# Expert weights fetched in 256 KB pieces, four at a time

## The diff under test

The transfers of experts 1 to 31 are cut. Gate and up become 16 pieces of 128 rows by 512 columns (256 KB), alternately of gate and of up, in the order in which TensorE uses the rows; down becomes 8 pieces of 128 rows by 512 columns, so its rows are fetched as halves of 2 KB. Each buffer has four semaphores, one for each piece in flight: SyncE issues piece i only when piece i-4 of the same matrices has landed. TensorE still waits for the whole of gate and up, or of down, before its first matmul on them, now on four semaphores. The order in which SyncE fetches the matrices, the buffers, the waits for free buffers and the weights of expert 0 are as they were.

```diff
@@ -54,6 +54,7 @@
 BUCKETS = 32
 BITS = 31
 FREE = 2
+GU_PIECES, D_PIECES, IN_FLIGHT = 16, 8, 4
 NEAR = 132
 SHARE = 2
 MINE = GROUP - SHARE
@@ -3066,10 +3067,18 @@
         names = ("xgF_in", "xF_ok", "began", "guF_ok", "sgF_ok", "hidF_ok", "hF_t", "hF_ok", "yF_ok", "yF_cp", "yF_st",
                  "xgS_in", "xS_ok", "guS_ok", "sgS_ok", "hidS_ok", "hS_t", "hS_ok", "yS_ok", "yS_cp", "yS_st", "go")
         sm = {n: a.sem(n) for n in names}
-        gu_in = [keep["ew_gu_in"], a.sem("gu_in1"), a.sem("gu_in2")]
-        d_in = [keep["ew_d_in"], a.sem("d_in")]
+        gu_in = [[a.sem(f"gu_in{n}{i}") for i in range(IN_FLIGHT)] for n in range(3)]
+        d_in = [[a.sem(f"d_in{n}{i}") for i in range(IN_FLIGHT)] for n in range(2)]
         block = a.block()
         quarters = io["xn2"].rearrange("r (q c) -> (r q) c", q=4)
+
+        def gu_before(e):
+
+            return 16 * GU_PIECES // IN_FLIGHT * (e // 3 - (e % 3 == 0))
+
+        def d_before(e):
+
+            return 16 * D_PIECES // IN_FLIGHT * (e // 2 - (e % 2 == 0))
 
         def first_small(eng, e):
 
@@ -3083,14 +3092,24 @@
         @block.sync
         def _(sp):
             def gate_up(e):
+                buf, landed, had = wgu[e % 3], gu_in[e % 3], gu_before(e)
                 if e >= 3:
                     sp.wait_ge(sm["began"], e - 1)
-                load_gate_up(sp, io, wgu[e % 3], e, gu_in[e % 3])
+                for i in range(GU_PIECES):
+                    name, k = ("w_gate", "w_up")[i % 2], i // 2
+                    if i >= IN_FLIGHT:
+                        sp.wait_ge(landed[i % IN_FLIGHT], had + 16 * (i // IN_FLIGHT))
+                    sp.dma_start(buf[:, k, i % 2, :], io[name][0, e, P * k:P * k + P, :]).then_inc(landed[i % IN_FLIGHT], 16)
 
             def down(e):
+                buf, landed, had = wd[e % 2], d_in[e % 2], d_before(e)
                 if e >= 2:
                     sp.wait_ge(sm["hF_t"], e)
-                load_down(sp, io, wd[e % 2], e, d_in[e % 2])
+                for i in range(D_PIECES):
+                    k, half = i // 2, 512 * (i % 2)
+                    if i >= IN_FLIGHT:
+                        sp.wait_ge(landed[i % IN_FLIGHT], had + 16 * (i // IN_FLIGHT))
+                    sp.dma_start(buf[:, k, half:half + 512], io["w_down"][0, e, P * k:P * k + P, half:half + 512]).then_inc(landed[i % IN_FLIGHT], 16)
 
             gate_up(1)
             down(1)
@@ -3212,7 +3231,11 @@
             ident = keep["ident"]
 
             def gate_up(e):
-                pe.wait_ge(gu_in[e % 3], 32 * (e // 3 + 1))
+                if e == 0:
+                    pe.wait_ge(keep["ew_gu_in"], 32)
+                else:
+                    for landed in gu_in[e % 3]:
+                        pe.wait_ge(landed, gu_before(e + 3))
                 pe.wait_ge(sm["xF_ok"], e + 1)
                 for k in range(KD):
                     for t in range(2):
@@ -3229,7 +3252,11 @@
                 mm.then_inc(sm["hF_t"], 1)
 
             def down(e):
-                pe.wait_ge(d_in[e % 2], 16 * (e // 2 + 1))
+                if e == 0:
+                    pe.wait_ge(keep["ew_d_in"], 16)
+                else:
+                    for landed in d_in[e % 2]:
+                        pe.wait_ge(landed, d_before(e + 2))
                 pe.wait_ge(sm["hF_ok"], e + 1)
                 if e:
                     pe.wait_ge(sm["yF_cp"], e)
```

## What the kernel has to compute

```python
hdn = jax.nn.silu(xb @ w_gate[e]) * (xb @ w_up[e])   # xb: the rows routed to e
y   = hdn @ w_down[e]
```

## Where the time went without the edit

| | before |
| --- | --- |
| time, median of 3 runs | 3210.26 us (3207.26 to 3219.04) |
| the profiled execution: its time | 3217.16 us |
| the profiled execution: its span | 3215.4 us |
| mean granted TensorE clock, as a share of 2.4 GHz | 0.908 |
| TensorE matmuls busy over the span | 2631.3 us (82%) |
| VectorE busy | 1601.5 us (50%) |
| ScalarE busy | 1121.0 us (35%) |
| GpSimd busy | 758.7 us (24%) |
| moved by DMA over the span | 464.44 MB, mean 144 GB/s |

### Profiler output for the unedited kernel

How to read it: one execution, slowest core, us unless ns; L and a number is a source line. 1 busy time by engine, 2 the same in 40 slices (tenths; PEclk the granted TensorE clock), 3 DMA queues, 4 the chain that set the end, 5 groups by cost and what they waited for, 6 DMA issues and landing times. The chain is left out here.

```text
span 3215.4 us, 53466 instructions
## 1 busy us (share of the span) xinstructions
PE 2631.3 (82%) x19445; PEld 1376.4 (43%) x19445; DVE 1601.5 (50%) x3928; ACT 1121.0 (35%) x2199; POOL 758.7 (24%) x905
## 2 busy tenths in 40 slices
PE   7998996885965767777996779995999999999960
PEld 3444443342642334554665544552444444444430
DVE  1147477686966689888884425565111111111126
ACT  1123263465644579874664310100111111111112
POOL 1314122031340333223333300000211121112125
PEclk9999998997977779988998889997999999999985
DMA  6010101011441323100005835541878768786648
GB/s 217 21 60 22 67 13 43 29 36 50 132 135 48 104 100 107 54 31 11 21 14 181 261 116 194 179 146 67 319 299 303 263 241 298 291 309 254 254 149 336
DMA packets 246941, 464.44 MB, mean 144 GB/s; under 512 B 38782, under 2 KB 105584, under 8 KB 246720
## 3 DMA queue, kind: packets, MB, share of 16 engines
q1 hardware_dynamic: 202028, 346.51, 30.3%
q0 software_dynamic: 26960, 86.99, 8.4%
q10 hardware_dynamic: 17732, 28.05, 2.4%
HBM read 365.98 MB, written 95.48 MB: 144 GB/s over the span
## 5 line engine op out<-in xcount | busy, mean ns | idle before, releaser
L791 PE MATMUL pj_cm<-pj_xT,pj_w 128*64 128x512 f32 (+1 forms) x1216 | 398.1, 603 | 8.0 <-ACT pj_xst L689 5.4
L791 PEld LDWEIGHTS pj_cm<-pj_xT,pj_w 128*64 128x64 f32 (+1 forms) x1216 | 154.0, 164 | 244.5 <-issue 231.9
L3193 DVE TENSOR_TENSOR ex_hidS<-ex_sgS,ex_pguS 128x128 f32<-128x128 f32 x85 | 24.5, 288 | 461.6 <-ACT ex_sgS L3137 461.6
L2280 PE MATMUL ap_SB<-keep_kT,ap_qs 64*128 64x512 f32 (+3 forms) x640 | 166.3, 625 | 52.2 <-DVE ap_m L2206 44.2
L2028 ACT ACTIVATE ap_PT<-ap_TB 128x512 f32<-128x512 f32 (+3 forms) x320 | 154.7, 529 | 149.2 <-PE ap_TB L2292 148.3
L2292 PE MATMUL ap_TB<-keep_const,ap_L 128*128 128x128 f32 x1088 | 170.6, 300 | 41.2 <-ACT ap_PT L2028 38.9
L2292 PEld LDWEIGHTS ap_TB<-keep_const,ap_L 128*128 128x128 f32 x1088 | 126.5, 150 | 147.5 <-issue 57.8
L2303 PE MATMUL ap_OB<-ap_PT,keep_V 128*64 128x128 f32 x2176 | 153.9, 302 | 42.2 <-ACT ap_PT L2028 42.2
L715 ACT ACTIVATE se_U<-se_sc,se_cand 128x512 bf16<-128x512 f32 (+4 forms) x141 | 162.1, 1151 | 62.9 <-DVEq L536 62.8
L515 DVE TENSOR_SCALAR_CACHE_REDUCE se_U<-se_sc,se_cand 128x384 bf16<-128x384 f32 (+7 forms) x162 | 165.0, 1050 | 12.9 <-issue 0.4
L2038 ACT ACTIVATE ap_L<-ap_L,ap_nm 128x128 f32<-128x128 f32 (+15 forms) x128 | 153.0, 1198 | 36.4 <-DVE ap_nm L2211 32.2
(11 more groups left out here) (596 smaller groups left out, 5071.7 us busy)
## 6 DMA issues: line engine op xcount, KB each, us to landing
pre_down_wd<-in_w_down SPq DMA_DIRECT2D x16, 2048.0 KB, 14.9
ex_wd<-in_w_down SPq DMA_DIRECT2D x16, 2048.0 KB, 14.8
pre_down_wgu<-in_w_gate SPq DMA_DIRECT2D x11, 2048.0 KB, 9.9
pre_down_wgu<-in_w_up SPq DMA_DIRECT2D x11, 2048.0 KB, 16.4
ex_wgu<-in_w_gate SPq DMA_DIRECT2D x11, 2048.0 KB, 9.9
ex_wgu<-in_w_up SPq DMA_DIRECT2D x11, 2048.0 KB, 15.3
pre_wo<-in_w_gate SPq DMA_DIRECT2D x10, 2048.0 KB, 10.2
pre_wo<-in_w_up SPq DMA_DIRECT2D x10, 2048.0 KB, 16.7
```

The source lines that it names most:

```text
L791: mm = pe.matmul(cm[u % 2][cols * n:cols * n + cols, 0:width_], w[:, k, c0:c0 + cols], xT[:, k, 0:width_], start=(k == 0), stop=(k == KD - 1))
L2280: pe.matmul(SB[:, 2 * (use % 2) + e, 0:w], qs[hs, j % 2, c, :], keep["kT"][hs, o:o + w], start=True, stop=True).then_inc(s_ok, 1)
```

## Timing with the edit

The kernel now needs 1.9% more time.

| | before | after |
| --- | --- | --- |
| time, median of 4 runs | 3209.57 us (3207.26 to 3219.04) | 3274.34 us (3264.32 to 3284.53) |
| ratio to before | | 1.0187 (95% interval 1.0173 to 1.0202) |
| span of the profiled execution | 3215.4 us | 3272.5 us |
| mean granted TensorE clock | 0.908 | 0.908 |

The account below looks back on a forecast made before the run. TensorE was taken to bound the experts, with capped weights just keeping up at some 260 GB/s. A few us lost on short experts and a few won made net about +5 us: 3215 us, 3190 to 3290 in 8 of 10 cases.

Parts of the forecast that it names:

- likeliest case: Whole kernel: weights just keep up with TensorE, net about +5 us, 3215 us; within 0.5% of before given 0.48.
- TensorE sets the pace in the experts: Two stretches of the experts before the change: TensorE's matmuls are busy 94.66 and 99.27 of 100 us.
- faster weights buy nothing: Expert weight loads: they land ahead of TensorE, so at most its small gaps, 0.7 to 5.3 us of 100, can be gained.
- 21 more issues an expert lie off the path: Weight issue in each expert: 21 added issues of about 0.4 us each, claimed not to delay the kernel.
- four pieces leave some 260 GB/s: Expert weight loads: 308 GB/s less sharing with gathers and stores leaves some 260, or 24 us for an expert's 6.29 MB.
- The 3 us: Estimated landing time of one 256 KB piece, beside a 128 KB load that lands in 2.6 us.
- the whole 3.4 us: Time per four pieces in flight: 3 us to land and 0.4 us until the successor's issue, giving 308 GB/s.
- The strongest way to the other side: Expert weights: slowest engine holds pieces, 220 GB/s or less, 28.6 us or more an expert, near 3260 us; slower by >0.5%: 0.37.
- less queued traffic might win a few us: Experts: a few us won where less queued traffic delays TensorE, set against a few lost on runs of short experts.
- 373 GB/s: DMA engines when full: about 373 GB/s, from 291 GB/s moved at a share of 0.78; 256 KB take 0.7 us.

## Review

### Why the prediction's range was right and its likeliest case wrong

**The main cause.** The change holds the expert weights to four pieces of 256 KB in flight. A piece landed 4.8 us (down) or 5.2 us (gate and up; both medians) after its issue, so 1 MB in flight could bring 4 x 262144 bytes / 4.8 us = 218 GB/s, or 202 GB/s by 5.2 us, and the queue moved 217 GB/s, while TensorE's pace of 26.9 us an expert asks for 6.29 MB / 26.9 us = 234 GB/s. The weights, and no longer TensorE, set the pace: the down matmul waited for them 52.0 us in 11 of 32 experts, and the expert stage grew from 860.1 to 927.0 us. With the cap taken away and the pieces kept, the kernel took 3222.7 us, 1.0025 times before, instead of 1.0187 times: so about 1.6 of the 1.9 points are the cap. With at most two pieces in flight it took 3600.17 us, with at most eight 3223.49 us.

**That TensorE sets the pace in the experts and that faster weights buy nothing: right for the kernel before.** SyncE waited 753 us for TensorE to free buffers, and no wait of TensorE was put down to weights.

**That 21 more issues an expert lie off the path: right within 0.3%.** The same pieces without the cap cost 0.25%, and SyncE, which issues them, still waited 396 us for TensorE to free buffers.

**That four pieces leave some 260 GB/s, 24 us an expert, just enough: wrong, and this is the step that failed.** It took a piece to land in 3 us, worked out from a load of 128 KB that landed in 2.6 us near the end of the program, and another 0.4 us until the next issue; that made 308 GB/s, from which a part was taken off for the other traffic. From this came the likeliest time of 3215 us, 59 us short of the 3274.34 us measured. The 3 us hold only with little in flight: with two in flight the pieces landed in 3.1 us. With four they took 4.8 to 5.2 us, with eight 5.8 to 7.8 us (all medians). The landing time belongs to the load that the weights themselves make. The term for it was too small by 1.8 to 2.2 us. With 4.8 to 5.2 us, which hold the other traffic already, in place of the whole 3.4 us, the sum is 202 to 218 GB/s, or 28.8 to 31.2 us for an expert's 6.29 MB, and an expert took 29.0 us (927.0 us / 32).

The Trainium skill, page "DMA: Bandwidth & Descriptors", section "Anatomy of one DMA — SWDGE (gpsimd) path", puts one transfer at about 2.0 us plus its bytes over 436 GB/s; it fits that for transfers issued by GpSimd, and these were issued by SyncE. By it 256 KB would be an estimated 2.6 us. Here the shortest landing of a down piece with two in flight was 2.4 us and the median 3.1 us, near it; the 4.8 us with four in flight show that its sum is that of a transfer alone and can't size a cap under load.

**The strongest way to the other side came true in its size and its course.** The prediction named it: a rate of 220 GB/s or less, 28.6 us or more an expert, TensorE waiting for down, and an end near 3260 us. Measured were 217 GB/s, 29.0 us, waits for weights at the down matmul alone, and 3274.34 us. The range reaches past this rival, up to 3290 us, and so holds the time. That the figures lie so near is in part luck: the 220 GB/s were set and not worked out, and the reason given, that pieces wait for their slowest DMA engine, was not tried. What it left out is the clock: after seven of the 11 stalls the 16 down matmuls took 5.1 to 6.1 us instead of 3.65 us (before, that was so after two waits in the whole stage), and TensorE's busy time in the stage grew by 14.3 us for the same matmuls.

**That less queued traffic might win a few us: not seen in the time.** The down matmul's other waits, those behind ScalarE's copy of the hidden rows, were 16.9 us before and 4.8 us after; but a wait for weights in the same place hides them, so this is no sign of a gain.

**What stays open.** The 0.25 to 0.31% (8 to 10 us) that all three uncapped or wider forms cost. The expert stage took 868.3 us without a cap, 869.2 us with at most eight pieces and 873.1 us with four of 512 KB, against 860.1 us before. These are the windows in that order (stretch, length, then busy us and instructions of PE, PEld, DVE, ACT, POOL, then the granted clock, DMA share and GB/s):

```profile
2247.60:3115.91 868.31, 838.08 (x9845) 381.06 (x9845) 95.14 (x233) 110.45 (x350) 157.58 (x231) 0.99 0.75 271
2250.82:3119.97 869.15, 840.19 (x9845) 393.86 (x9845) 95.13 (x233) 110.45 (x350) 157.55 (x231) 0.99 0.77 271
2247.43:3120.54 873.11, 839.53 (x9845) 384.46 (x9845) 95.07 (x233) 110.36 (x350) 157.00 (x231) 0.99 0.75 269
```

Without a cap the down matmul waited 23.1 us for ScalarE's copy of the hidden rows, where before the same waits were 16.9 us. One of these waits in the timeline of all engines, without a cap, after the line that sums them up:

```profile
PE ex_pyF L3261 <- ACT ex_hTF L3177: 23.1, 13, 3.1
...
2796.49 0.38 ACT L3162 ACTIVATE ex_yS<-ex_pyS 128x256 f32<-128x256 f32 x1 [7.48 <-DMA yslot<-ex_yS]
2796.77 0.38 ACT L3177 ACTIVATE ex_hTF<-ex_phF 128x256 f32<-128x256 f32 x1
...
2797.40 1.97 PE L3261 MATMUL ex_pyF<-pre_down_wd,ex_hTF 128*64 128x512 f32 x4 [3.05 <-ACT ex_hTF L3177]
```

ScalarE, in order, held by the store of the last result rows, copies late and TensorE waits. The kernel before has the same chain (at 2763 us TensorE waited 3.54 us so). So part of the rest may be stores that land later, but with eight in flight these waits were 14.6 us, fewer than before, and the time was the same as without a cap; no run separates it.

### What to carry to other kernels

A cap on transfers in flight is a cap on the rate: bytes in flight over the time to landing, and the landing time must be that under the load the cap leaves, not that of a lone transfer. Before capping, compare that rate with what the consumer takes per unit of work (here 234 GB/s): 1 MB in flight fell 7% short of it and cost 1.9%, 2 MB was enough, and 512 KB cost 12%. In a profile, look at whom the issuing queue waits for: as long as it waits for free buffers the weights are ahead, and when it waits for its own transfers they have become the limit.

### What the hardware showed that was not expected

Landing time grew with the bytes in flight although the DMA engines were, in the mean over the stage, not full: medians of 3.0 to 3.3 us at 512 KB, 4.8 to 5.2 us at 1 MB and 5.8 to 7.8 us at 2 MB in pieces of 256 KB, at DMA shares of 0.60, 0.77 and 0.77. So the rate grows much less than the cap: going from 512 KB to 1 MB raised it from 160 to 217 GB/s. Why the landing time grows no run here shows.

Each transfer brings small packets of its own. The packets of the whole program, before:

```profile
DMA packets 246941, 464.44 MB, mean 144 GB/s; under 512 B 38782, under 2 KB 105584, under 8 KB 246720
```

and after:

```profile
DMA packets 273234, 464.52 MB, mean 142 GB/s; under 512 B 49198, under 2 KB 116000, under 8 KB 273008
```

Those under 512 bytes grew by 10416, which is 16 for each of the 31 x 21 = 651 added transfers. The engines' share over the stage rose from 0.73 at 273 GB/s before to 0.75 at 271 GB/s with the pieces uncapped. With four in flight it was 0.77 at only 254 GB/s, so the share doesn't follow the bytes alone, and the rate of full engines can't be had by dividing one by the other, as the prediction did for its 373 GB/s: the same sum gives 330 GB/s here.
